# Two matrices or six beside each row tile: a repacked first stage of a two-branch mixer kernel

## Chip, cores and metric

The kernel runs on all 8 cores of one Trainium2 chip. Each core computes 256 of the 2048 rows of the sequence by itself; nothing is exchanged between cores. The metric is the device time of the slowest core in microseconds (us).

## What is computed

The reference, cut to its core (D is 1024, heads are 64 wide, 16 query heads share 2 key/value heads, windows are two chunks of 64 rows):

```python
h = rms_norm(x, norm_pre)
xa, b, c, za, q, k, v, zb, ga, gb = split(h @ w_in)        # w_in: 1024 x 8448
u_a = b * causal_conv3(c * xa) * silu(za)
u_b = sliding_window_attention_with_sinks(q, k, v, sinks) * silu(zb)
merged = sigmoid(ga) * (u_a @ w_proj_a) + sigmoid(gb) * (u_b @ w_proj_b)
x = x + rms_norm(merged @ w_out, norm_post)
```

All is float32. Products are made to that accuracy from rounded halves: each operand is split into a high and a low part (fp32r), and each product is three matmuls, high by high, high by low and low by high.

## The kernel before

**Pieces.** The weights come from memory in pieces of 128x1024 (512 KB), each split by ScalarE (ACT) into `w_hi` (L572) and by VectorE (DVE) into `w_lo` (L766). Raw pieces have 5 slots, split pieces a ring of 8. SyncE (SP) issues all the loads in one queue, in order; before piece p it waits until piece p-5 is split (L340).

**Jobs.** One job is a column tile of 128 outputs (or, later, a row tile of 512), that is 8 row tiles k of 128 inputs, 3 matmuls each, in one PSUM bank. v and k are made over 320 tokens (own and halo), the other column tiles over 258. A chunk of four column tiles (`q` 0 to 3, `zb` 0 to 3, `xa`, `c`, ...) reads the same four pieces, two row tiles in each. Its first job waits for each piece in turn. Jobs run in the order of `CHUNKS`; what ACT and DVE do between them is written out by job number: `HI_BESIDE` and `LO_BESIDE` name the pieces split beside a job, `DRAINED_BESIDE` and `SPLIT_BESIDE` the results taken out of PSUM.

**Head.** The transposed rows come as 8 tiles of 128x320, packed with v's and k's columns into five transfers (0, 1, 2-3, 4-5, 6-7), 2308 KB in all. TensorE (PE) first runs 10 warming multiplications (L491), then jobs 0 and 1 (v, k) side by side: per row tile 6 matmuls of 320 columns. q's four tiles follow side by side (jobs 2 to 5), and then `zb` 0 and 1 side by side (6, 7); the others run one after the other. SP issues the five head transfers, pieces 2, 3, 4, then the plain rows of x (two of 512 KB and the halo of 256 KB) and then pieces 5 and on.

**Row norm.** The normalising factor is applied to results, so it is late: ACT squares the x rows (L624), DVE adds epsilon (L853), POOL takes the power (L1051), PE spreads it over partitions (`norm_spread`, L479 and L484) inside q's jobs, after row tile 5, ACT copies it (L732), and DVE then drains v (L865) and k (L867). Until v and k are drained their banks are held.

**In this kernel** the six jobs 0 to 5 have banks 0 to 3, 6 and 7; the spread factor goes to bank 5 and v's transposition to bank 4. Jobs 6 and later go round banks 0 to 3.

Of the kernel before, what the change touches and what calls it, by code (L numbers as in the profile page):

```python
# [162 lines left out]
def build_program():
# [41 lines left out]
    stage = sb("stage", [P, HEAD_AT[-1]])  # L205
    gpre = stage[:, 0:KT]

    def xt(k):
        begin = HEAD_PARTS[HEAD_PART[k]][0]
        at = KT + begin * (TH + KV) + (k - begin) * TH  # L210
        return stage[:, at:at + TH]

    def kv_raw(n):
        begin, end = HEAD_PARTS[n]
        at = KT + begin * KV + end * TH
        return stage[:, at:at + (end - begin) * KV]

    def kv_split(ring, n):
        begin, end = HEAD_PARTS[n]
        p = begin * KV_PIECES // KT  # L220
        return ring[:, p, begin * KV - p * PIECE:end * KV - p * PIECE]
# [111 lines left out]
    with ctx, nc.Block() as block:  # L333

        @block.sync
        def _(sp):
# [26 lines left out]
        def _(pe):  # L363
# [7 lines left out]
            def channel_tile(j, k, tokens, wide=WIDE):  # L371

                first, n = JOBS[j][2:]
                per = PIECE // wide
                p = first + k // per
                if n == 0 and p >= KV_PIECES and k % per == 0:

                    pe.wait_ge(wlo_ready, p + 1)
                if j == 0 and k == HEAD_PARTS[HEAD_PART[k]][0]:

                    pe.wait_ge(*kv_signal(HEAD_PART[k], part_lo_ready, wlo_ready))
                if j == 0:

                    pe.wait_ge(hlo_ready, k + 1)
# [742 lines left out]
```

## Time and profile before

| what | value |
|---|---|
| runs, us | 290.86, 310.25, 289.75; median 290.86 |
| profiled execution, us | 291.28 |
| its span, slowest core (3), us | 289.5; the eight cores 285.8 to 289.5 |
| PE busy | 277.6 us (96%) |
| DVE busy | 194.0 us (67%) |
| ACT busy | 165.8 us (57%) |
| DMA, mean over the span | 178 GB/s |

The profiled execution's time is 1.8 us above its span. Spans are from the first to the last instruction of one core. All times below count from the start of that core's span. A matmul's recorded end is modelled, and successive matmuls overlap in the records; the distance between starts is the rate.

### The profile page before, as it was taken

Reading aid. Unit: us, or ns where it says so; the run is one execution under the profiler, and the core shown is the slowest. Engines: PE = TensorE matmul, PEld = TensorE weight load, DVE = VectorE, ACT = ScalarE, POOL = GpSimd, SP = SyncE. Lnnn points to the kernel's source line nnn. Section 1 sums busy time; section 2 is a strip of 40 time slices with the busy share of each in tenths; the row PEclk is TensorE's granted clock in tenths of the full one; section 3 lists DMA queues with packets and bytes.
Section 4 is the critical chain, followed back from the end, with each engine's and each line's share of the span. In section 5 each row is a group of like instructions: output and inputs, shape, how many; then the busy total and the mean of one; then the engine's idle time right before and its main releaser. Section 6 shows DMA issues by size and latency. Waiting matters only on the chain.

```text
span 289.5 us, 5483 instructions; the slowest of 8 cores (285.8 to 289.5 us)
## 1 busy us (share of the span) xinstructions
PE 277.6 (96%) x1866; PEld 258.0 (89%) x1866; DVE 194.0 (67%) x274; ACT 165.8 (57%) x297; POOL 3.1 (1%) x12
## 2 busy tenths in 40 slices
PE   7697999999999999999999999999999999999992
PEld 7687999999999999999999988888888888888891
DVE  2642988869968867878787666594883574479142
ACT  4636967367556628739646779659753615526020
POOL 1001000000000000000000000000000000000000
PEclk9799999999999999999999999999999999999998
DMA  6998679957726652564845442655655538523021
GB/s 172 304 299 307 184 250 186 322 163 204 221 84 208 196 178 87 207 200 102 275 155 147 147 145 74 217 168 185 231 203 162 208 126 305 162 75 144 1 75 72
DMA packets 14651, 51.76 MB, mean 179 GB/s; under 512 B 1760, under 2 KB 1760, under 8 KB 14624
## 3 DMA queue, kind: packets, MB, share of 16 engines
q1 hardware_dynamic: 14480, 51.39, 56.2%
q8 instruction: 16, 0.26, 0.4%
q14 instruction: 11, 0.09, 0.1%
q10 hardware_dynamic: 144, 0.02, 0.0%
HBM read 50.35 MB, written 1.05 MB: 178 GB/s over the span
## 4 chain that ended last, share of the span: by engine, by line
PE 88%; DMA 6%; SPq 2%; ACT 1%; issue 0%; DVE 0%; POOL 0%; DVEq 0%; POOLq 0%; ACTq 0%
PE bank L368 84%; DMA x_rows<-x_own 6%; PE bank L434 1%; PE bank L446 1%; SPq L341 1%; SPq L344 1%; PE bank L471 1%; ACT gates L624 0%; ACT gate_b L624 0%; POOL x_rstd L1051 0%; PE bank L479 0%; DVE x_rows L1033 0%; SPq L348 0%; DVEq L333 0%; POOLq L333 0%
## 5 line engine op out<-in xcount | busy, mean ns | idle before, releaser
L766 DVE TENSOR_TENSOR w_lo<-w_raw,w_hi 128x1024 fp32r<-128x1024 f32 x88 | 105.7, 1220 | 32.4 <-ACT w_hi L572 32.2
L368 PE MATMUL bank<-h_hi,w_hi 128*128 128x258 f32 (+1 forms) x400 | 114.7, 287 | 2.7 <-DVE w_lo L761 2.2
L368 PE MATMUL bank<-h_lo,w_hi 128*128 128x258 f32 (+1 forms) x400 | 113.9, 285 | 0.0
L368 PE MATMUL bank<-h_hi,w_lo 128*128 128x258 f32 (+1 forms) x400 | 113.7, 284 | 0.0
L572 ACT ACTIVATE w_hi<-w_raw 128x1024 fp32r<-128x1024 f32 x88 | 88.6, 1050 | 16.8 <-PE bank L368 8.8
L368 PEld LDWEIGHTS bank<-h_hi,w_hi 128*128 128x128 f32 x400 | 76.0, 190 | 3.1 <-issue 3.1
L368 PEld LDWEIGHTS bank<-h_lo,w_hi 128*128 128x128 f32 x400 | 76.0, 190 | 0.0
L368 PEld LDWEIGHTS bank<-h_hi,w_lo 128*128 128x128 f32 x400 | 76.0, 190 | 0.0
L368 PE MATMUL bank<-w_hi,ua_hi 128*128 128x512 f32 (+1 forms) x72 | 26.7, 371 | 0.0
L368 PE MATMUL bank<-w_hi,ua_lo 128*128 128x512 f32 (+1 forms) x72 | 26.4, 366 | 0.0
L368 PE MATMUL bank<-w_lo,ua_hi 128*128 128x512 f32 (+1 forms) x72 | 26.3, 366 | 0.0
L586 ACT ACTIVATE probs<-probs,negm,q_scale 128x128 f32<-128x128 f32 x32 | 15.4, 484 | 17.3 <-DVE negm L788 17.3
L368 PE MATMUL bank<-w_hi,h_hi 128*128 128x512 f32 x64 | 25.1, 392 | 0.0
L368 PE MATMUL bank<-w_lo,h_hi 128*128 128x512 f32 x64 | 25.0, 390 | 0.0
L368 PE MATMUL bank<-w_hi,h_lo 128*128 128x512 f32 x64 | 25.0, 390 | 0.0
L368 PEld LDWEIGHTS bank<-w_hi,ua_hi 128*128 128x128 f32 x72 | 13.6, 189 | 2.3 <-issue 0.3
L368 PEld LDWEIGHTS bank<-w_hi,ua_lo 128*128 128x128 f32 x72 | 13.6, 189 | 2.3
L368 PEld LDWEIGHTS bank<-w_lo,ua_hi 128*128 128x128 f32 x72 | 13.6, 189 | 2.1
L368 PEld LDWEIGHTS bank<-w_hi,h_lo 128*128 128x128 f32 x64 | 12.0, 188 | 2.5
L368 PEld LDWEIGHTS bank<-w_hi,h_hi 128*128 128x128 f32 x64 | 12.0, 188 | 2.3
L368 PEld LDWEIGHTS bank<-w_lo,h_hi 128*128 128x128 f32 x64 | 12.0, 188 | 2.3
L674 ACT ACTIVATE gates<-bank,half_rstd 128x512 f32<-128x512 f32 x8 | 5.5, 681 | 13.7 <-PE bank L368 13.7
(103 smaller groups left out, 286.6 us busy)
## 6 DMA issues: line engine op xcount, KB each, us to landing
w_raw<-pieces SPq DMA_DIRECT2D x88, 512.0 KB, 4.6
stage<-head SPq DMA_DIRECT2D x3, 576.0 KB, 8.5
x_rows<-x_own SPq DMA_DIRECT2D x2, 512.0 KB, 17.4
out<-x_rows SPq DMA_DIRECT2D x4, 256.0 KB, 2.1
stage<-norm_post SPq DMA_DIRECT2D x1, 512.0 KB, 9.2
stage<-head SPq DMA_DIRECT2D x1, 292.0 KB, 3.2
stage<-head SPq DMA_DIRECT2D x1, 288.0 KB, 3.5
gates<-x_halo SPq DMA_DIRECT2D x1, 256.0 KB, 18.7
```

Of the source, the lines that this page charges most:

```text
L341: sp.dma_start(w_raw[:, p % RAW, :], pieces[p]).then_inc(raw_loaded[p % RAW], 16)
L344: sp.dma_start(stage[:, HEAD_AT[n]:HEAD_AT[n + 1]], head[n]).then_inc(head_loaded[n], 16)
L368: mm = nc.tensor.matmul(dst, s, v, start=first and n == 0, stop=last and n == 2)
L434: mm = nc.tensor.matmul(scores_banks[:, c // 2, c % 2, :, :], queries[:, s % 4, c, :], keys[:, s % GROUPS, :, c * CHUNK:(c + 2) * CHUNK], ...
L446: mm = nc.tensor.transpose(bank[:, TURN_BANK, c * P:(c + 1) * P], probs[:, s % 2, c, :], ident[:, :])
L471: mm = nc.tensor.transpose(bank[:, TURN_BANK + n % 2, k * P:(k + 1) * P], merged[:, t, at:at + P], ident[:, :])
L572: A.activation(w_hi[:, p % RING, :], w_raw[:, p % RAW, :], ACT.Copy).then_inc(whi_ready, 1)
L586: A.activation(probs[:, s % 2, c, :], probs[:, s % 2, c, :], ACT.Exp, bias=negm[:, c:c + 1], scale=q_scale[:, c:c + 1], accum_out=esum[:, ...
L674: A.activation(tanh_wide[:, t, :], job_bank(j), ACT.Tanh, scale=half_rstd[:, t:t + 1]).then_inc(frees(j), 1)
L766: V.tensor_tensor(w_lo[:, p % RING, :], w_raw[:, p % RAW, :], f(w_hi[:, p % RING, :]), ALU.subtract).then_inc(wlo_ready, 1)
```

## The change

The head becomes nine transfers: the first has row tile 0 of the transposed rows with v's and k's columns of it (292 KB), the second q's four column tiles of row tile 0 (256 KB), and seven more have one row tile each with all six column tiles (544 KB each); 4356 KB in all. Each is split in one ACT and one DVE instruction (768 columns for the last seven). v, k and q 0 to 3 are now six jobs run side by side over each row tile, in 18 matmuls per tile; for tile 0 v's and k's high parts are multiplied before their low parts are there.

The staging area and the raw slots are now one tensor, `early`, in which the head lies over four of the five raw slots. A slot's first load waits for a count of split head parts (`RAW_FIRST`). Worked out from the constants, the slots' counts are 7, 8, 9, 9, 9, and the first piece to be loaded after the head (piece 6) takes slot 4.

SP's order is: nine head parts, the four `zb` pieces 6 to 9, x's rows and halo, piece 10 and on. `zb` 0 and 1 (jobs 6, 7, side by side) use banks 4 and 5. The spreading of the norm moves behind job 8 into bank 6, v's transposition behind job 10. The squares stand on ACT at jobs 2 and 4, behind the splits of pieces 6 to 9; the copies of q stand between them. On ACT piece 12 is split at job 7, ahead of the tanh of `zb` 0 and 1, and piece 13 at job 8, behind that tanh.

```diff
@@ -47,20 +47,26 @@
 PIECE = 1024
 RAW, RING = 5, 8
 
-KV_PIECES = 2
-KV = PIECE * KV_PIECES // KT
-HEAD_PARTS = [(0, 1), (1, 2), (2, 4), (4, 6), (6, 8)]
-HEAD_AT = [KT + begin * (TH + KV) for begin, _ in HEAD_PARTS] + [KT + KT * (TH + KV)]
-HEAD_AT[0] = 0
-HEAD_PART = [n for n, (begin, end) in enumerate(HEAD_PARTS) for _ in range(begin, end)]
-PIECE_ENDS = [end * KV_PIECES % KT == 0 for _, end in HEAD_PARTS]
-
-ROWS_BEFORE = 5
+
+HEAD_JOBS = 6
+HEAD_COLS = HEAD_JOBS * P
+HEAD_PIECES = KT * HEAD_COLS // PIECE
+
+
+HEAD_PARTS = [(0, 0, 2 * P), (None, 2 * P, HEAD_COLS)] + [(k, k * HEAD_COLS, (k + 1) * HEAD_COLS) for k in range(1, KT)]
+HEAD_AT = [0]
+for tile, begin, end in HEAD_PARTS:
+    HEAD_AT.append(HEAD_AT[-1] + (tile is not None) * TH + end - begin + (tile == 0) * KT)
+STAGE = 7 * PIECE // 2 + KT
+RAW_AT = STAGE + D
+RAW_FIRST = [sum(at < RAW_AT + (slot + 1) * PIECE for at in HEAD_AT[:-1]) for slot in range(RAW)]
+
+ROWS_BEFORE = 10
 WARM = 10
 CHANNEL_MAJOR = ("q", "zb", "xa", "c", "za", "b")
 CHUNKS = (
...
@@ -94,28 +100,28 @@
 
 JOB_BANKS = 4
 TURN_BANK, SCORE_BANK, VALUE_BANK = 4, 5, 6
-EARLY_BANKS = (0, 1, 2, 3, VALUE_BANK, VALUE_BANK + 1)
-EARLY = len(EARLY_BANKS)
-JOB_BANK = [EARLY_BANKS[j] if j < EARLY else (j - EARLY) % JOB_BANKS for j in range(len(JOBS))]
+EARLY_BANKS = (0, 1, 2, 3, VALUE_BANK, VALUE_BANK + 1, TURN_BANK, SCORE_BANK)
+EARLY = HEAD_JOBS
+JOB_BANK = [EARLY_BANKS[j] if j < len(EARLY_BANKS) else (j - EARLY) % JOB_BANKS for j in range(len(JOBS))]
 
 
 DRAINED_WITH = [j + (kind in CHANNEL_MAJOR and n % 2 == 0) for j, (kind, _, _, n) in enumerate(JOBS)]
 RELEASE = [(JOB_BANK[last], sum(DRAINED_WITH[i] == i and JOB_BANK[i] == JOB_BANK[last] for i in range(last + 1)))
            for last in DRAINED_WITH]
 
-SIDE_BY_SIDE = {jobs[0]: jobs for jobs in (range(0, FIRST_JOB[1]), range(FIRST_JOB[1], EARLY), range(EARLY, EARLY + 2))}
-
-NORM_JOB = 2
-DRAINED_BESIDE = {0: [], 1: [], NORM_JOB: [0, 1], NORM_JOB + 1: [2, 3]}
-DRAINED_BESIDE.update((j, [j]) for j in range(NORM_JOB + 2, len(JOBS)))
-
-
-SPLIT_BESIDE = {**DRAINED_BESIDE, NORM_JOB: [], NORM_JOB + 1: [3, 1], 5: [], 11: [11, 5]}
-
-
-NORM_AFTER = 5
-
-TURN_V_AFTER = EARLY
+SIDE_BY_SIDE = {jobs[0]: jobs for jobs in (range(0, EARLY), range(EARLY, EARLY + 2))}
+
+NORM_JOB, NORM_AFTER = EARLY, EARLY + 2
+MEAN_JOB = EARLY - 1
+SQUARES_AT = {2: (0, 1), 4: (1, NT + 1)}
+DRAINED_BESIDE = {j: [] for j in range(EARLY)}
+DRAINED_BESIDE.update((j, [j]) for j in range(EARLY, len(JOBS)))
+DRAINED_BESIDE[NORM_JOB] = [0, 1]
+
+
+SPLIT_BESIDE = {**DRAINED_BESIDE, NORM_JOB: [], 1: [3], 3: [5], 8: [1]}
+
+TURN_V_AFTER = 10
 
 
...
@@ -139,25 +145,25 @@
 
 
 
-FIRST_COUNTS = {1: (3, 1), 2: (1, 3, 0, 0)}
+FIRST_COUNTS = {1: (4, 0, 0, 0, 0, 0), 2: (2, 1, 1, 0)}
...
@@ -290,10 +295,17 @@
         return ap.bitcast(f32)
 
 
-    def kv_signal(n, part_ready, piece_ready):
-
-        ends = sum(PIECE_ENDS[:n + 1])
-        return (piece_ready, ends) if PIECE_ENDS[n] else (part_ready, n + 1 - ends)
+    def raw_slot(p):
+
+        return (p - HEAD_PIECES - 1) % RAW
+
+    def raw_turn(p):
+
+        return sum(raw_slot(o) == raw_slot(p) for o in range(HEAD_PIECES, p + 1))
+
+    def wlo_count(p):
+
+        return p + 1 - HEAD_PIECES
 
     def job_bank(j):
         return bank[:, JOB_BANK[j], :]
...
 
-                if p >= RAW:
-                    sp.wait_ge(wlo_ready, p - RAW + 1)
-                sp.dma_start(w_raw[:, p % RAW, :], pieces[p]).then_inc(raw_loaded[p % RAW], 16)
+                if raw_turn(p) == 1:
+                    sp.wait_ge(part_lo_ready, RAW_FIRST[raw_slot(p)])
+                else:
+                    sp.wait_ge(wlo_ready, wlo_count(p - RAW))
+                sp.dma_start(w_raw[:, raw_slot(p), :], pieces[p - HEAD_PIECES]).then_inc(raw_loaded[raw_slot(p)], 16)
 
             for n in range(len(HEAD_PARTS)):
-                sp.dma_start(stage[:, HEAD_AT[n]:HEAD_AT[n + 1]], head[n]).then_inc(head_loaded[n], 16)
-            for p in range(KV_PIECES, ROWS_BEFORE):
+                sp.dma_start(early[:, HEAD_AT[n]:HEAD_AT[n + 1]], head[n]).then_inc(head_loaded[n], 16)
+            for p in range(HEAD_PIECES, ROWS_BEFORE):
                 load(p)
             for t in range(NT):
                 sp.dma_start(x_rows[:, t, :], x_own[t]).then_inc(rows_loaded[t], 16)
@@ -351,7 +365,7 @@
                 load(p)
                 if p == 2 * RING:
 
-                    sp.wait_ge(wlo_ready, KV_PIECES)
+                    sp.wait_ge(part_lo_ready, len(HEAD_PARTS))
                     sp.dma_start(gpost[:, :], norm_post.to_broadcast([P, D])).then_inc(gpost_loaded, 16)
             for n, (t, begin, end) in enumerate(STORED_PARTS):
 
...
+                pe.wait_ge(hhi_ready, 1)
+                pe.wait_ge(part_hi_ready, 1)
+                nc.tensor.matmul(v_to, v_w[0], v_h[0], start=True, stop=False)
+                nc.tensor.matmul(k_to, k_w[0], k_h[0], start=True, stop=False)
+
+                pe.wait_ge(hlo_ready, 1)
+                nc.tensor.matmul(v_to, v_w[0], v_h[1], start=False, stop=False)
+                nc.tensor.matmul(k_to, k_w[0], k_h[1], start=False, stop=False)
+
+                pe.wait_ge(part_lo_ready, 1)
+                nc.tensor.matmul(v_to, v_w[1], v_h[0], start=False, stop=False)
+                nc.tensor.matmul(k_to, k_w[1], k_h[0], start=False, stop=False)
+
+                pe.wait_ge(part_lo_ready, 2)
+                for j in range(2, HEAD_JOBS):
+                    three(*head_tile(j, 0), True, False)
+
+            def head_jobs():
+
+                head_first()
+                for k in range(1, KT):
+
+                    pe.wait_ge(hlo_ready, k + 1)
+                    pe.wait_ge(part_lo_ready, k + 2)
+                    for j in range(HEAD_JOBS):
+                        mm = three(*head_tile(j, k), False, k == KT - 1)
+                        if k == KT - 1:
+                            mm.then_inc(job_done, 1)
 
             def token_job(j, first, t, halves, at):
                 for k in range(KT):
                     if t == 0 and k % 2 == 0:
 
-                        pe.wait_ge(wlo_ready, first + k // 2 + 1)
+                        pe.wait_ge(wlo_ready, wlo_count(first + k // 2))
                     mm = three(job_bank(j), [u[:, k, at + t * P:at + (t + 1) * P] for u in halves],
                                [piece_tile(w, first, k, slice(0, WIDE)) for w in (w_hi, w_lo)], k == 0, k == KT - 1)
...
@@ -414,6 +457,7 @@
             def values_turned():
 
                 pe.wait_ge(*drained(JOB["v", 0]))
+                pe.wait_ge(*drained(EARLY + 1))
                 for c in range(NC):
...
@@ -475,13 +519,14 @@
             def norm_spread():
 
                 pe.wait_ge(xrs_ready, 1)
+                pe.wait_ge(*drained(EARLY - 1))
                 for n, (begin, end) in enumerate(BLOCKS):
-                    mm = nc.tensor.matmul(bank[:, SCORE_BANK, begin:end], x_rstd[:, n:n + 1].to_broadcast([P, P]),
+                    mm = nc.tensor.matmul(bank[:, VALUE_BANK, begin:end], x_rstd[:, n:n + 1].to_broadcast([P, P]),
                                           ident[:, 0:end - begin], start=True, stop=True)
 
                 pe.wait_ge(twin_ready, 1)
                 for n in range(2):
-                    mm = nc.tensor.matmul(bank[:, SCORE_BANK, TH + n:TH + NC:2], twin[:, n, :], x_rstd[:, 0:NT],
+                    mm = nc.tensor.matmul(bank[:, VALUE_BANK, TH + n:TH + NC:2], twin[:, n, :], x_rstd[:, 0:NT],
                                           start=True, stop=True)
                 mm.then_inc(rstd_spread, 1)
...
@@ -514,6 +559,8 @@
 
                     pe.wait_ge(ublo_ready, PAIRS // 2)
                     token_job(j, first, n, (ub_hi, ub_lo), 0)
+                if j == NORM_AFTER:
+                    norm_spread()
                 if j == TURN_V_AFTER:
                     values_turned()
...
 
-            def kv_hi(n):
-
-                A.activation(kv_split(w_hi, n), kv_raw(n), ACT.Copy).then_inc(
-                    kv_signal(n, part_hi_ready, whi_ready)[0], 1)
+            def head_hi(n):
+
+                A.activation(head_split(w_hi, n), head_raw(n), ACT.Copy).then_inc(part_hi_ready, 1)
 
             def split_hi(p):
-                act.wait_ge(raw_loaded[p % RAW], 16 * (p // RAW + (p % RAW >= KV_PIECES)))
+                act.wait_ge(raw_loaded[raw_slot(p)], 16 * raw_turn(p))
                 if p >= RING:
                     act.wait_ge(job_done, FIRST_JOB[PIECES[p - RING] + 1])
-                A.activation(w_hi[:, p % RING, :], w_raw[:, p % RAW, :], ACT.Copy).then_inc(whi_ready, 1)
+                A.activation(w_hi[:, p % RING, :], w_raw[:, raw_slot(p), :], ACT.Copy).then_inc(whi_ready, 1)
 
             def copy_low(s):
 
...
@@ -680,22 +727,16 @@
             act.dma_start(consts[:, :], small).then_inc(consts_loaded, 16)
             act.wait_ge(pool_set, 2)
             A.activation(half_rstd[:, :], mhalf[:, :], ACT.Copy)
-            for k in range(KT):
-                n = HEAD_PART[k]
+            act.wait_ge(pool_set, 3)
+            for n, (k, _, _) in enumerate(HEAD_PARTS):
 
                 act.wait_ge(head_loaded[n], 16)
-                A.activation(h_hi[:, k, :], xt(k), ACT.Copy, scale=gpre[:, k:k + 1]).then_inc(hhi_ready, 1)
-                if k == HEAD_PARTS[n][0]:
-                    kv_hi(n)
-            for p in HI_BESIDE[-1]:
-                split_hi(p)
-
-            act.wait_ge(pool_set, 3)
+                if k is not None:
+                    A.activation(h_hi[:, k, :], xt(k), ACT.Copy, scale=gpre[:, k:k + 1]).then_inc(hhi_ready, 1)
+                head_hi(n)
             act.wait_ge(consts_loaded, 16)
 
             for j, (kind, tile, first, n) in enumerate(JOBS):
-                if j == NORM_JOB - 2:
-                    x_norm()
                 if j in MAX_AT:
                     copy_low(MAX_AT[j])
                 if j in EXP_AT:
@@ -726,13 +767,15 @@
                     merged_hi(0, 1)
                 if kind == "gb" and tile == (1, 0):
                     merged_hi(0, 0)
-                if j == NORM_JOB:
-
-                    act.wait_ge(rstd_spread, 1)
-                    A.activation(rstd[:, :], bank[:, SCORE_BANK, 0:TH], ACT.Copy).then_inc(rstd_ready, 1)
+                if j in SQUARES_AT:
+                    x_norm(*SQUARES_AT[j])
                 for p in HI_BESIDE[j]:
                     split_hi(p)
                 if j == NORM_JOB:
+
+                    act.wait_ge(rstd_spread, 1)
+                    A.activation(rstd[:, :], bank[:, VALUE_BANK, 0:TH], ACT.Copy).then_inc(rstd_ready, 1)
+                if j == NORM_JOB + 1:
                     norm_forms()
                 if j in PROBS_AT:
```

## Rows read from the trace of the kernel before

**Rows 1.** The cores: span and mean granted TensorE clock of each.

```profile
core 0: 285.8 us, clock 0.994
...
core 3: 289.5 us, clock 0.990
```

**Rows 2.** Waits of PE, core 3, first 60 us: total, times, longest.

```profile
PE bank L368 <- DVE w_lo L761: 2.2, 1, 2.2
...
PE bank L479 <- POOL x_rstd L1051: 1.6, 1, 1.6
PE bank L368 <- DVE w_lo L766: 0.6, 1, 0.6
```

**Rows 3.** The chain that ended last, core 3: start us, us, what, instructions.

```profile
6.50 18.47 DMA x_rows<-x_own
...
25.05 0.82 ACT gate_b L624
...
28.67 0.85 PE bank L479 x6
...
29.92 8.68 PE bank L368 x72
...
39.04 17.15 PE bank L368 x144
```

**Rows 4.** The same chain of core 0.

```profile
26.28 8.69 PE bank L368 x72
...
35.41 17.15 PE bank L368 x144
```

**Rows 5.** Timeline, core 3, PE: start us, us, operation, idle before and releaser.

```profile
1.97 4.61 PE L491 MATMUL bank<-ident 128*128 128x128 f32 x20 [1.97 <-POOL ident L1043]
6.23 0.61 PE L368 MATMUL bank<-h_hi,w_hi 128*128 128x320 f32 x1
...
7.15 0.31 PE L368 MATMUL bank<-h_hi,w_hi 128*128 128x320 f32 x1
...
8.33 0.31 PE L368 MATMUL bank<-h_hi,w_lo 128*128 128x320 f32 x1
10.81 0.60 PE L368 MATMUL bank<-h_hi,w_hi 128*128 128x320 f32 x1 [2.18 <-DVE w_lo L761]
```

**Rows 6.** Stretches, core 3: stretch, length, busy PE, PEld, DVE, ACT, POOL, clock, DMA.

```profile
10.00:13.00 3.00, 2.19 (x8) 2.22 (x9) 2.35 (x5) 2.10 (x5) 0.00 (x0) 0.59 1.01 334
```

**Rows 7.** Timeline, core 3, ACT and DVE: the operations that the change repeats or moves.

```profile
8.69 0.56 ACT L687 ACTIVATE h_hi<-stage 128x320 fp32r<-128x320 f32 x1 [2.67 <-DMA stage<-head]
9.16 0.61 ACT L565 ACTIVATE w_hi<-stage 128x512 fp32r<-128x512 f32 x1
...
9.87 0.69 DVE L761 TENSOR_TENSOR w_lo<-stage,w_hi 128x512 fp32r<-128x512 f32 x1
...
28.39 1.06 ACT L572 ACTIVATE w_hi<-w_raw 128x1024 fp32r<-128x1024 f32 x1 [0.21 <-DMA w_raw<-pieces]
...
33.74 1.20 ACT L655 ACTIVATE queries<-bank 64x512 fp32r<-64x512 f32 x2
...
39.00 1.23 DVE L766 TENSOR_TENSOR w_lo<-w_raw,w_hi 128x1024 fp32r<-128x1024 f32 x1
...
42.04 0.69 DVE L875 TENSOR_TENSOR gates<-bank,rstd 128x512 f32<-128x512 f32 x1
...
42.82 0.63 ACT L663 ACTIVATE gates<-gates 128x512 f32<-128x512 f32 x1 [1.20 <-DVE gates L875]
```

**Rows 8.** Timeline, core 3, ACT: first instructions after three landings.

```profile
4.39 0.56 ACT L687 ACTIVATE h_hi<-stage 128x320 fp32r<-128x320 f32 x1 [1.33 <-DMA stage<-head]
...
22.20 1.06 ACT L624 ACTIVATE gate_b<-x_rows 128x1024 f32<-128x1024 f32 x1 [0.98 <-DMA x_rows<-x_own]
...
25.05 1.06 ACT L624 ACTIVATE gate_b<-x_rows 128x1024 f32<-128x1024 f32 x1 [1.70 <-DMA x_rows<-x_own]
```

**Rows 9.** Timeline, core 0, ACT: the two landings of x rows.

```profile
18.83 1.06 ACT L624 ACTIVATE gate_b<-x_rows 128x1024 f32<-128x1024 f32 x1 [0.16 <-DMA x_rows<-x_own]
...
20.99 1.06 ACT L624 ACTIVATE gate_b<-x_rows 128x1024 f32<-128x1024 f32 x1 [1.01 <-DMA x_rows<-x_own]
```

**Rows 10.** DMA issue at 29.6 us, core 3, alone in its queue: KB, us to landing.

```profile
w_raw<-pieces SPq DMA_DIRECT2D x1, 512.0 KB, 3.8
```

More of the change, by code:

```diff
@@ L61 @@
 CHUNKS = (
-    [("kv", 0)]
-    + [(kind, 0) for kind in ("q", "zb", "xa", "c", "za", "b")]
+    [("kvq", 0)]
+    + [(kind, 0) for kind in ("zb", "xa", "c", "za", "b")]
     + [(kind, 1) for kind in ("xa", "c", "za", "b", "q", "zb")]
@@ L75 @@
     FIRST_JOB.append(len(JOBS))
-    if kind == "kv":
-        JOBS += [("v", 0, first, 0), ("k", 0, first, 1)]
-        PIECES += [chunk] * 2
+    if kind == "kvq":
+        JOBS += [("v", 0, first, 0), ("k", 0, first, 1)] + [("q", n, first, n) for n in range(4)]
+        PIECES += [chunk] * HEAD_PIECES
     elif kind in TOKEN_MAJOR:
@@ L136, with splits @@
 GATES = [(kind, tile) for kind, tile, _, n in JOBS if kind in ("za", "zb") and n % 2 == 1]
-FIRST_COUNTS = {1: (3, 1), 2: (1, 3, 0, 0)}
+FIRST_COUNTS = {1: (4, 0, 0, 0, 0, 0), 2: (2, 1, 1, 0)}
 HI_COUNTS = {4: (1, 2, 1, 0), 2: (2, 2)}
 LO_COUNTS = {4: (0, 2, 1, 1), 2: (1, 3)}
-def splits(counts, ahead):
-    beside = {j: [] for j in range(-1, len(JOBS))}
+def splits(counts):
+    beside = {j: [] for j in range(len(JOBS))}
     for chunk in range(1, len(CHUNKS) + 1):
@@ L152, in splits @@
         jobs = range(FIRST_JOB[chunk - 1], FIRST_JOB[chunk])
-        for j, n in zip(jobs, FIRST_COUNTS.get(chunk, counts[len(jobs)])):
-            beside[j - ahead * (chunk in FIRST_COUNTS)] += pieces[:n]
+        for j, n in zip(jobs, FIRST_COUNTS.get(chunk, counts[len(jobs)] if len(jobs) in counts else ())):
+            beside[j] += pieces[:n]
             pieces = pieces[n:]
     return beside
-HI_BESIDE = splits(HI_COUNTS, 1)
-LO_BESIDE = splits(LO_COUNTS, 0)
+HI_BESIDE = splits(HI_COUNTS)
+LO_BESIDE = splits(LO_COUNTS)
 def build_program():
@@ L203, in build_program, with head_raw, head_split @@
     y = gate_b[:, :, :].rearrange("p k n -> p (k n)").rearrange("p (t d) -> p t d", t=NT)
-    stage = sb("stage", [P, HEAD_AT[-1]])
-    gpre = stage[:, 0:KT]
+    stage = early[:, 0:STAGE]
+    gpre = early[:, 0:KT]
     def xt(k):
[L209 to L221, printed above, removed]
+        n = [tile for tile, _, _ in HEAD_PARTS].index(k)
+        at = HEAD_AT[n] + (k == 0) * KT
+        return early[:, at:at + TH]
+    def head_raw(n):
+        begin, end = HEAD_PARTS[n][1:]
+        return early[:, HEAD_AT[n + 1] - (end - begin):HEAD_AT[n + 1]]
+    def head_split(ring, n):
+        begin, end = HEAD_PARTS[n][1:]
+        return ring[:, 0:HEAD_PIECES, :].rearrange("p r n -> p (r n)")[:, begin:end]
     v_turned, k_normed = stage[:, 0:TH], stage[:, TH:2 * TH]
@@ L233, in build_program @@
     x_rows = sb("x_rows", [P, NT, D])
-    gpost = stage[:, HEAD_AT[-1] - D:]
+    gpost = early[:, STAGE:RAW_AT]
     consts = sb("consts", [P, CW * KT + PAIRS + 1])
@@ L369, in three, with channel_tile @@
                 return mm
-            def channel_tile(j, k, tokens, wide=WIDE):
+            def channel_tile(j, k, tokens):
                 first, n = JOBS[j][2:]
[L374 to L384, printed above, removed]
+                if n == 0 and k % 2 == 0:
+                    pe.wait_ge(wlo_ready, wlo_count(first + k // 2))
                 cols = slice(n * P, (n + 1) * P)
-                return three(job_bank(j)[:, 0:tokens.stop - tokens.start],
-                             [piece_tile(w, first, k, cols, wide) for w in (w_hi, w_lo)],
+                return three(job_bank(j)[:, 0:tokens.stop - tokens.start], [piece_tile(w, first, k, cols) for w in (w_hi, w_lo)],
                              [h[:, k, tokens] for h in (h_hi, h_lo)], k == 0, k == KT - 1)
@@ L617, in merged_hi, with x_norm @@
                              scale=0.5).then_inc(mhi_ready, 1)
-            def x_norm():
-                for n, rows in enumerate([x_rows[:, t, :] for t in range(NT)] + [halo_rows]):
+            def x_norm(begin, end):
+                for n, rows in list(enumerate([x_rows[:, t, :] for t in range(NT)] + [halo_rows]))[begin:end]:
                     act.wait_ge(rows_loaded[n], 16)
@@ L1104, in lay_out @@
         own = padded[core * T:core * T + TH].T.reshape(KT, P, TH).transpose(1, 0, 2)
-        kv = np.concatenate(list(pieces[:KV_PIECES]), axis=1).reshape(P, KT, KV)
-        head = [np.concatenate([own[:, begin:end].reshape(P, -1), kv[:, begin:end].reshape(P, -1)], axis=1)
-                for begin, end in HEAD_PARTS]
+        head = [np.concatenate(([] if k is None else [own[:, k]]) + [kvq[:, begin:end]], axis=1)
+                for k, begin, end in HEAD_PARTS]
         head[0] = np.concatenate([by_partition(a["norm_pre"][0]), head[0]], axis=1)
```

65 lines of the change are left out of this document (36 added, 29 removed).

## The prediction, made before the changed kernel was run

> **What bounds the kernel now.** I read the cores first: spans lie between 285.8 us (core 0) and 289.5 us (core 3), the slowest [rows 1]. Then the waits of PE: on core 3 the engine, 96% busy by the page, waits for work in three places, all in the first 30 us: 2.2 us for a low part of the head, 0.6 us for a piece and 1.6 us for the norm [rows 2]. After that it never waits. So the change can only move time in the first 50 us, and everything behind is a fixed rest. The chain shows where it begins: after the norm's spreading come 72 matmuls from 29.92, and a run of 144 from 39.04 [rows 3]. 144 in 17.15 us is 0.119 us each for 258 tokens. Three jobs (72) into that run, at 39.04 + 8.58 = 47.6, job 10 ends, and 289.5 - 47.6 = 241.9 us remain. On core 0 the same point is 35.41 + 8.58 = 44.0 [rows 4], and 285.8 - 44.0 = 241.8 remain. Two cores agree to 0.1 us. I therefore ask one thing: when does job 10 end after the change, with v's transposition, which moves behind it? That transposition is the 0.44 us between 38.60 (29.92 + 8.68) and 39.04 [rows 3]; before, it is already in the 47.6.
>
> **Start.** PE's first product stands at 6.23, where the warming multiplications end (from 1.97, recorded as 4.61 us) [rows 5]. They are kept, so multiplying high parts early gains nothing here: 0, and at best the few tenths between DVE's last part and 6.23. Eight starts between 7.15 and 8.33 give 0.147 us for a matmul of 320 tokens [rows 5]. Six of those follow for row tile 0 (to about 7.6, as in the first six before), then q's twelve by 0.119, 1.4 us, to 9.1. Their 256 KB lie where the second transfer lay and cost nothing if landed and split by 7.6; a late one costs up to 0.5 us.
>
> **Row tile 1.** Before, PE waits from 8.64 to 10.81 for the third transfer, which landed just before ACT's 8.69 (8.6) [rows 5, 7]. The queue's content up to there was 1156 KB; after the change it is 292 + 256 + 544 = 1092 KB, so I take a landing at 8.5. From landing to product took 2.2 us with 512 columns. A split of 1024 columns costs 1.06 against 0.61 us on ACT and 1.23 against 0.69 on DVE [rows 7], so 768 columns add 0.22 and 0.27, and the chain is 2.7 us. PE goes on at 11.2: idle 2.1 us in place of 2.2. The clock behind this gap is an open size: on core 3 it was 0.59 in the stretch from 10 to 13 [rows 6], level 1.2 GHz for most of it, after the engine had stood idle for 2.2 us. Some cores show it, others don't, and the mean clocks of 0.994 and 0.990 hint at which. I cost it at 0 on a core like 0 and 1.5 us on one like 3.
>
> **Row tiles 1 to 7** are 7 x (6 x 0.147 + 12 x 0.119) = 7 x 2.31 = 16.2 us of PE. DMA: the head's 4356 KB are exactly what lay in the queue up to the first x rows before (2308 + 3 x 512 + 512), and these landed at 22.1 on core 3 and 18.75 on core 0 [rows 8, 9]. The last part is therefore ready for PE at 24.8 or 21.4, ahead of its turn at 25.1 or later. ACT needs 1.4 us and DVE 1.5 us per part, under PE's 2.31, so they hide. The head ends at 11.2 + 16.2 = 27.4 on core 0 and 28.9 with the slower clock. This is the gain of the change: before, q waited for pieces and the norm here (0.6 + 1.6 us on core 3), now neither is between.
>
> **The queue behind the head.** This is where I expect it to be lost. SP waits for all nine parts to be split before it issues piece 6, since the count for slot 4 is 9. Everything is queued behind that wait: pieces 7 to 9, x's rows, the halo, piece 10 and on. Split ends 2.45 us after the last landing: 21.2 on core 0, 24.55 on core 3. A piece alone in the queue takes 3.8 us [rows 10], so piece 6 lands at 25.1 or 28.45, and is ready after 0.1 + 1.06 + 0.1 + 1.23 + 0.2 = 2.7 us [rows 7], at 27.8 or 31.15. Stall: 0.4 or 2.25 us. The pieces behind come at the rate of a full queue. From the first landing (just before 4.39, 292 KB) to the second x rows (25.0 on core 3 [rows 8], 20.9 on core 0 [rows 9], the same first one assumed) 4576 KB, 8.94 pieces, took 20.7 or 16.6 us: 2.31 or 1.86 us for a piece. The trace has no refill of an empty queue this deep, so these are my two ends. PE needs only 1.43 us for a piece with two jobs on it, so pieces 7 to 9 each stall it, by 0.5 or 0.9 us. `zb` 0 and 1 (5.7 us) end at 34.8 or 39.5, job 8 at 37.7 or 42.4. (With an empty DMA in view, the Trainium skill, page "DMA: Bandwidth & Descriptors", section "Anatomy of one DMA — SWDGE (gpsimd) path", states a fixed 2.0 us and bytes/436e3 us per transfer: an estimate by it is 3.2 us for 512 KB. The 3.8 us of the trace is for another issuing path, and on 8 loading cores; by the page's figure everything from here is 0.6 us earlier. The row decides. The page's section "Rules for kernel authors" would have the transfer issued early, so that the fixed cost lies under compute; the wait for the ninth part is against it.)
>
> **The norm.** On ACT the order is hi of piece 9 (landing 30.7 or 35.4, so done 31.9 or 36.5), q copies 1.2 [rows 7], first squares, q copies, second squares. The x rows land at 34.4 or 40.0 (second). The second squares begin at 35.5 or 40.1, and from such a start to PE's spreading it took 28.67 - 25.05 = 3.6 us [rows 3]: 39.1 or 43.7. PE is done with job 8 at 37.7 or 42.4, so it stalls 1.4 or 1.3 us, about the old 1.6. The spreading itself takes 29.92 - 28.67 = 1.25 us [rows 3], as before: to 40.4 or 44.9. Job 9 to 43.2 or 47.8.
>
> **Piece 13.** Job 10 reads pieces 10 to 13 at once. ACT splits 13 only behind the tanh of `zb` 0 and 1, that waits for DVE's product with the spread factor, and that stands behind v's and k's draining and the low part of piece 12. For core 0: factor copied after hi of piece 11, at 40.8; low part of 11 to 41.6; v and k (0.4 each) to 42.5; low part of 12 to 43.7; gates product 0.69 [rows 7] to 44.4; tanh 0.63 to 45.1; high part to 46.1; low part to 47.4; PE 47.6. PE wants it 18 matmuls into job 10, at 43.2 + 2.15 = 45.4: stall 2.2. Job 10 ends at 48.3, v's transposition at 48.75. On core 3, landings every 2.31 us put piece 13 at 50.4, ready at 53.1, job 10's end at 53.8 and the transposition's at 54.3.
>
> **Sum.** Core 0: 48.75 against 44.0, +4.75, span 290.6. Core 3: 54.3 against 47.6, +6.7, span 296.2. With the 1.8 us around the span: 292.4 and 298.0. The slow rate of core 3 hangs on a few late landings, so I take the middle for the slowest core, 295.2. The profiled execution (291.28) lies 0.4 us above the median of the runs shown (290.86); taking that off, **295 us**, 1.4% more. Within 2% a measurement of this kernel can hardly tell a difference from none.
>
> **Rivals.**
> A (forecast, 0.57): emptied queue, three small stalls, norm and piece 13: 292 to 296.7.
> B (0.27), slower by over 2%: refill at 2.31 us a piece on the worst core. The place is pieces 7 to 13, the price 298.0; one more stretch at 1.2 GHz behind the 2 us stall at piece 13, where nothing absorbs it, adds 1.5 to 299.5. For it: core 3's landings and its clock after an idle of the same length [rows 6]. Against it: core 0. It decides when a piece takes more than some 2.2 us (292.4 at 1.86 and 298.0 at 2.31, in a straight line).
> C (0.14), as fast or a little faster: the queue refills ahead of PE and the norm and piece 13 are ready in time. Then core 3 has 28.9 + 5.72 + 2.86 + 1.25 + 5.72 + 0.44 = 44.9 against 47.6, that is 288.6, less the 0.4: 288. Against it: piece 13's chain counts 7.2 us from the end of the spreading even on core 0, and PE gives it 5.0.
> D (0.02), over 2% faster (below 285): the 2.1 us gap at row tile 1 would have to go too; nothing in the change shortens it. That the six jobs side by side bring no cover at all, with PE starved between parts, belongs to B: it needs parts 0.3 us later than the same bytes landed before.
>
> **Range.** C's upper half down to 290 and B up to 299.5 leave out less than 2 in 10. Chances: faster 0.02, same 0.70 (A and C and B's lowest part), slower 0.28.
>
> **What would show it.** In the changed profile: no wait of PE between row tiles 2 and 7; SP's wait for `part_lo_ready` of 9, and DMA idle for some 4 us after 20; ACT waiting for piece 6; PE waits for low parts of pieces 6 to 9; the spreading waiting for POOL by 1 to 2 us near 40; and a wait of about 2 us for piece 13's low part inside job 10. Wrong would be: a refill with a piece every 1.3 us, or a head whose parts land later than the same bytes before.

## The result and the profile after

The changed kernel is slower: against the kernel before, with a median of 291.03 us in six runs, the ratio is **1.0224 (1.0179 to 1.027)**. Of its own six runs, whose plain median is 308.31 us, four, and one of the six before (310.25 us), were in a slower state of the chip in which some cores' clock is held lower: the ratio rests on the two others, 295.99 and 297.63 us, and such runs, and the half of the chip (cores 0 to 3 or 4 to 7) in which it shows, are left out of all comparisons below. The mean of these two, 296.8, over the mean of the five others before, 290.65, is 1.021. The kernel is slower beyond doubt; whether by more than 2% stays open, as the interval lies on both sides.

First the cores of the changed kernel (span, mean granted clock):

```profile
core 0: 293.2 us, clock 0.986
...
core 3: 292.5 us, clock 0.989
...
core 6: 294.3 us, clock 0.985
```

Against [rows 1], core 0 lost 7.4 us and core 3 3.0: the loss isn't one core's, and the slowest is now core 6. The waits of PE on core 6:

```profile
PE bank L382 <- DVE w_lo L808: 3.0, 4, 2.2
PE bank L382 <- DVE w_lo L804: 2.6, 2, 2.2
...
PE bank L524 <- POOL x_rstd L1093: 1.2, 1, 1.2
```

The gap at the head (L804) and the wait for the norm (L524) are near what they were in [rows 2]: the longest at the head is 2.2 us as there, the norm's 1.2 against 1.6. Core 0 before had no wait for the norm at all. New are four waits for pieces (L808), 3.0 us: 0.20, 0.30 and 0.34 for pieces 7 to 9 and 2.19 for piece 13. The chain says what stands behind them (start, us, what):

```profile
21.26 0.33 SPq L355
...
21.68 6.43 DMA early<-pieces
...
30.66 12.12 DMA early<-pieces
...
49.05 1.07 PE bank L382 x6
50.13 0.85 PE bank L462 x4
50.98 9.60 PE bank L382 x72
```

SP issues piece 6 at 21.26 us and from there to 42.8 the chain is mostly transfers; before, it had left them at 25 us [rows 3]. How SP was held shows in its own waits, and what it did to the DMA engines in the stretches (columns as in [rows 6]):

```profile
SPq L354 <- DVE w_lo L808: 29.1, 12, 6.7
SPq L352 <- DVE w_lo L804: 15.4, 1, 15.4
```

```profile
16.00:19.00 3.00, 3.00 (x25) 3.00 (x25) 2.51 (x5) 2.53 (x5) 0.00 (x0) 1.00 0.57 209
19.00:22.00 3.00, 3.00 (x26) 3.00 (x25) 2.25 (x4) 1.11 (x2) 0.00 (x0) 1.00 0.00 0
22.00:25.00 3.00, 3.00 (x25) 3.00 (x24) 0.00 (x0) 0.00 (x0) 0.00 (x0) 1.00 0.85 214
...
46.00:49.70 3.70, 1.51 (x13) 1.33 (x12) 2.02 (x3) 3.34 (x6) 0.00 (x0) 1.00 1.00 209
49.70:53.10 3.40, 3.40 (x18) 3.40 (x17) 2.45 (x6) 0.76 (x2) 0.00 (x0) 0.50 1.00 234
```

SP stands 15.4 us at the count of nine parts. In 19 to 22 us the mean busy share of the DMA engines, the last column but one, is 0.00: three microseconds in which PE is at full work and the shared resource that it will want next does nothing. The last row is the half clock (0.50, that is 1.2 GHz) behind the last wait. Then ACT, and DVE, on core 6, a timeline of each (start, us, operation, idle before and releaser):

```profile
25.73 1.06 ACT L618 ACTIVATE w_hi<-early 128x1024 fp32r<-128x1024 f32 x1 [5.62 <-DMA early<-pieces]
...
36.77 1.06 ACT L670 ACTIVATE gate_b<-x_rows 128x1024 f32<-128x1024 f32 x1
...
42.92 1.06 ACT L618 ACTIVATE w_hi<-early 128x1024 fp32r<-128x1024 f32 x1 [0.63 <-DMA early<-pieces]
...
46.00 0.63 ACT L710 ACTIVATE gates<-gates 128x512 f32<-128x512 f32 x1 [1.48 <-DVE gates L917]
46.54 1.04 ACT L618 ACTIVATE w_hi<-early 128x1024 fp32r<-128x1024 f32 x1
```

```profile
45.23 0.68 DVE L917 TENSOR_TENSOR gates<-bank,rstd 128x512 f32<-128x512 f32 x1
47.68 1.23 DVE L808 TENSOR_TENSOR w_lo<-early,w_hi 128x1024 fp32r<-128x1024 f32 x1 [1.77 <-ACT w_hi L618]
```

ACT has nothing for 5.6 us until piece 6. Piece 13 is the 46.54: behind the tanh of 46.00, which is behind DVE's 45.23. And PE:

```profile
11.20 0.38 PE L382 MATMUL bank<-h_hi,w_hi 128*128 128x320 f32 x1 [2.20 <-DVE w_lo L804]
...
40.50 0.85 PE L524 MATMUL bank<-ident,x_rstd 128*128 128x128 f32 x6 [1.25 <-POOL x_rstd L1093]
49.05 0.36 PE L382 MATMUL bank<-h_hi,w_hi 128*128 128x258 f32 x1 [2.19 <-DVE w_lo L808]
```

### The profile page after: what moved, and what is told of

The parts are those of the page before. It is cut to its first block, busy times and chain, and to the rows that moved or that the text cites. A ratio compares the mean times of both kernels' runs of the same rounds, so it can differ in the third digit from the quotient of the medians.

```text
span 294.3 us, 5480 instructions; the slowest of 8 cores (291.5 to 294.3 us)
## 1 busy us (share of the span) xinstructions
PE 279.6 (95%) x1866; PEld 259.0 (88%) x1866; DVE 194.4 (66%) x274; ACT 166.5 (57%) x297; POOL 3.1 (1%) x12
## 4 chain that ended last, share of the span: by engine, by line
PE 81%; DMA 11%; DVE 2%; ACT 2%; issue 1%; SPq 1%; DVEq 0%; POOLq 0%; ACTq 0%
PE bank L382 78%; DMA early<-pieces 6%; DMA early<-head 4%; PE bank L478 1%; PE bank L490 1%; ACT w_hi L618 1%; SPq L358 1%; DVE w_lo L808 1%; PE bank L515 1%; DVE w_lo L804 1%; PE bank L462 0%; DVE x_rows L1075 0%; ACT w_hi L612 0%; DVE gates L917 0%; DVEq L345 0%
## 5 line engine op out<-in xcount | busy, mean ns | idle before, releaser
L808 DVE TENSOR_TENSOR w_lo<-early,w_hi 128x1024 fp32r<-128x1024 f32 x84 | 100.9, 1220 | 38.5 <-ACT w_hi L618 38.4
L618 ACT ACTIVATE w_hi<-early 128x1024 fp32r<-128x1024 f32 x84 | 84.7, 1049 | 19.6 <-DMA early<-pieces 10.5
L632 ACT ACTIVATE probs<-probs,negm,q_scale 128x128 f32<-128x128 f32 x32 | 15.4, 483 | 17.2 <-DVE negm L830 17.2
```

Source lines behind the costliest of these rows:

```text
L618: A.activation(w_hi[:, p % RING, :], w_raw[:, raw_slot(p), :], ACT.Copy).then_inc(whi_ready, 1)
L632: A.activation(probs[:, s % 2, c, :], probs[:, s % 2, c, :], ACT.Exp, bias=negm[:, c:c + 1], scale=q_scale[:, c:c + 1], accum_out=esum[:, ...
L808: V.tensor_tensor(w_lo[:, p % RING, :], w_raw[:, raw_slot(p), :], f(w_hi[:, p % RING, :]), ALU.subtract).then_inc(wlo_ready, 1)
```

## Experiments

The ratios are against the kernel before on the same chip. Beside them stands a second number that the one slowest core moves less: the core median, that is the median span over the comparable cores of all runs of a kernel (12 to 68 spans for a changed kernel, 88 to 164 for the kernel before). For the kernel before it was 287.25 us beside e1 to e4, 287.2 beside e5 to e8 and 287.9 beside e9 and e10. For the changed kernel it is 292.95, +5.7 if set against the 287.25 of the other series.

**e1: no wait ahead of piece 6.** Theory: the emptied queue costs. Rival: the norm and the order on ACT and DVE.

```diff
                 if raw_turn(p) == 1:
-                    sp.wait_ge(part_lo_ready, RAW_FIRST[raw_slot(p)])
+                    if raw_slot(p) < RAW - 1:
+                        sp.wait_ge(part_lo_ready, RAW_FIRST[raw_slot(p)])
```

> The changed kernel without SP's wait ahead of piece 6, whose raw slot the head doesn't touch; pieces 7 to 9 keep their waits for 7, 8 and 9 split parts. Theory (the emptied queue is what costs): piece 6 lands near 20.6 us in place of 25 to 26, the pieces behind follow without a gap every 1.9 us, piece 13 lands near 38 in place of 45; no wait of PE for pieces 6 to 9; the spreading of the norm near 37 in place of 41; one stall of 1.5 us is left at piece 13. Spans 3 to 4 us under the changed kernel's, ratio to the kernel before 1.005 (0.998 to 1.012). Rival (the norm and the order on ACT and DVE bound it, the same bytes being behind): only the first stall of 0.4 to 1 us goes, ratio 1.018 to 1.02.

Measured: 1.009 (1.0067 to 1.0112), core median 289.05, +1.8. One wait taken away gives back 3.9 of 5.7 us. The 5.7 is from another chip; e2 and e3 below differ by the same edit on one chip, and there it is 292.75 against 289.05, 3.7 us. e1's core 3, waits of PE and stretches:

```profile
PE bank L383 <- DVE w_lo L809: 1.4, 1, 1.4
PE bank L383 <- DVE w_lo L805: 1.3, 1, 1.3
PE bank L525 <- POOL x_rstd L1094: 0.8, 1, 0.8
```

```profile
19.00:22.00 3.00, 3.00 (x26) 3.00 (x25) 2.65 (x6) 2.50 (x4) 0.00 (x0) 1.00 0.92 240
22.00:25.00 3.00, 3.00 (x26) 3.00 (x25) 1.92 (x2) 1.06 (x1) 0.00 (x0) 1.00 0.86 217
```

The DMA share in 19 to 22 us is 0.92 in place of 0.00. Of the four waits for pieces one is left, 1.4 us, at piece 13; the norm's wait is 0.8. The theory holds, its numbers too. The spans also show what the clock costs once PE is not late: cores 1 and 5, which had the half clock near 12 us, took 290.4 and 290.5 us, core 2, which had it from 45 us, behind its wait at piece 13, 291.1, the five others 288.1 to 288.8.

**e2: piece 13 ahead of the tanh**, in the changed kernel.

```diff
-FIRST_COUNTS = {1: (4, 0, 0, 0, 0, 0), 2: (2, 1, 1, 0)}
+FIRST_COUNTS = {1: (4, 0, 0, 0, 0, 0), 2: (2, 2, 0, 0)}
```

> The changed kernel with piece 13 split beside job 7, directly behind piece 12 and ahead of the tanh of zb 0 and 1, on ACT and on DVE. Theory (emptied queue): piece 13 only lands near 45 us, so it is ready near 48 in place of 49: 1 us gained, ratio 1.018. Rival (order on ACT and DVE): the whole stall of 2.2 us at piece 13 goes, ratio 1.014 or less.

Measured: 1.0232 (1.0197 to 1.0268), core median 292.75: nothing gained. Both were wrong. The theory had piece 13's landing in the way, and it was not: PE has no wait at piece 13 left on any core. But the gain that the rival promised is not there. In the changed kernel's profile only five of the eight cores had that wait (0.68 to 2.36 us), and on five cores of this one a new wait stands two jobs on, at job 12 (PE, core 3):

```profile
52.27 0.36 PE L382 MATMUL bank<-h_hi,w_hi 128*128 128x258 f32 x1 [0.98 <-DVE gates L917]
```

**e3: both edits.**

> Both edits together: no wait ahead of piece 6, and piece 13 ahead of the tanh. Theory: with the queue full the order on ACT is what is left, so now the second edit is worth its full 1.5 us: no wait of PE for a piece between row tile 2 and job 14, job 10 and v's transposition end near 44 us, ratio 0.997 (0.990 to 1.003). Rival (the six jobs side by side cost by themselves, through the gap at row tile 1 and the clock): it stays over 1.008.

Measured: 1.0089 (1.0059 to 1.0118), core median 289.05: the same as e1. The 1.5 us at piece 13 are gone, and on core 3 1.24 us stand at job 12. PE, then DVE:

```profile
48.30 0.36 PE L383 MATMUL bank<-h_hi,w_hi 128*128 128x258 f32 x1 [1.24 <-DVE gates L918]
```

```profile
45.45 1.99 DVE L957 TENSOR_TENSOR keys<-early,keys 64x320 fp32r<-64x320 f32 x4 [1.12 <-ACT keys L692]
47.46 0.69 DVE L918 TENSOR_TENSOR gates<-bank,rstd 128x512 f32<-128x512 f32 x1
```

Job 12 needs bank 2, which holds `zb` 2 until DVE's product at 47.46 drains it, and that product stands behind the keys' low parts. The stall was turned into another wait on the same engine.

**e4: the wait alone, in the kernel before.** It leaves everything else as it was.

```diff
+            sp.wait_ge(hlo_ready, KT)
             for p in range(KV_PIECES, ROWS_BEFORE):
                 load(p)
```

> The kernel before, with one wait added: SP issues piece 2 only when all eight row tiles of the head are split (near 15 us), which empties the queue as the change does. Theory: piece 2 lands near 19 us in place of 14, everything behind it 5 us later, the norm spread near 30 to 31 in place of 25 to 28: ratio 1.016 (1.010 to 1.022). Rival (what is lost in the changed kernel comes from its layout, and a wait of SP is made good by the queue's spare bandwidth within a few pieces): under 1.006.

Measured: 1.0228 (1.0202 to 1.0255), core median 293.45, +6.2. As much as the whole change. On its core 0 ACT gets piece 2 here:

```profile
18.18 1.06 ACT L573 ACTIVATE w_hi<-w_raw 128x1024 fp32r<-128x1024 f32 x1 [4.57 <-DMA w_raw<-pieces]
```

It is more than I expected (1.016), though piece 2 came no later than said. What I had left out is the clock: on all eight cores it was the half for one or two periods of 3.4 us behind the idle of 2.6 to 6.3 us. A period is 1.7 us of work, and the excess is 2.0 us; that fits, and no run separates it. The rival is out: a queue held back is not made good by spare bandwidth.

**e5: e3 with the keys behind the gate of `zb` 2 and 3.**

```diff
-SPLIT_BESIDE = {**DRAINED_BESIDE, NORM_JOB: [], 1: [3], 3: [5], 8: [1]}
+SPLIT_BESIDE = {**DRAINED_BESIDE, NORM_JOB: [], 1: [3], 3: [5], 8: [], 9: [9, 1]}
```

(with DVE's first product for `xa` waiting for the keys' low parts, whose source it overwrites).

> The kernel of e3 with the split of the keys moved from job 8 to job 9 on ACT and from job 9 to job 10 on DVE, behind the gate of zb 2 and 3. Theory (what e3 removed at piece 13 came back as a wait of job 12 for its bank, since the product that drains zb 2 and 3 stood behind the keys): the 0.9 to 1.3 us near 48 us go, no wait of PE behind the norm's spreading, undisturbed cores near 287.5 us, ratio 1.004 (1.000 to 1.008). Rival (the slowest core is set by the half clock that some cores get behind the first gap, and not by these waits): 1.008 or more, with the slowest cores those that show the half clock near 12 us.

One comparable run, of 292.05 us, so there is no ratio. Core median 289.25: no gain over e1 or e3. The wait near 48 us is gone on every core, so that part of the theory holds; the time isn't. One thing speaks for the rival: of the four comparable cores of the profile the slowest, core 7 with 289.6 us, is the one with the half clock near 12 us (the others took 288.0 to 288.5). Its core 6, PE and DVE:

```profile
67.91 0.36 PE L383 MATMUL bank<-h_hi,w_hi 128*128 128x258 f32 x1 [0.77 <-DVE w_lo L809]
```

```profile
61.34 1.23 DVE L809 TENSOR_TENSOR w_lo<-early,w_hi 128x1024 fp32r<-128x1024 f32 x1 [2.23 <-ACT w_hi L619]
...
63.09 0.68 DVE L1046 TENSOR_TENSOR v_lo<-bank,v_hi 128x512 fp32r<-128x512 f32 x1
...
66.54 1.23 DVE L809 TENSOR_TENSOR w_lo<-early,w_hi 128x1024 fp32r<-128x1024 f32 x1
```

PE is now ahead of DVE and waits for it 20 us later. The kernel before had no such wait: its core 3 waits for nothing between 30 and 100 us.

**e6: e5 with row tile 1 in two transfers** (288 KB for v and k, 256 KB for q), and PE's waits for the split parts changed to match.

```diff
-HEAD_PARTS = [(0, 0, 2 * P), (None, 2 * P, HEAD_COLS)] + [... for k in range(1, KT)]
+HEAD_PARTS = [(0, 0, 2 * P), (None, 2 * P, HEAD_COLS), (1, HEAD_COLS, HEAD_COLS + 2 * P),
+              (None, HEAD_COLS + 2 * P, 2 * HEAD_COLS)] + [... for k in range(2, KT)]
```

> e5 with row tile 1 sent in two transfers as row tile 0 is (288 KB for v and k, 256 KB for q). Theory (the gap before row tile 1 is one of arrival: row tile 2 can't start before 13.2 us in either): PE's one gap of 2 us becomes two, near 8 and near 12, of about the same sum, row tile 2 starts at the same time, typical spans unchanged within 0.3 us. Rival (the size of the transfer makes the gap): row tile 2 starts 0.8 to 1 us earlier, and all spans are that much shorter. Open beside both: whether the clock falls less often behind two short gaps.

Measured: 1.0059 (1.0024 to 1.0094), core median 288.35, 0.9 us under e5. PE on its core 6:

```profile
10.81 0.36 PE L384 MATMUL bank<-h_hi,w_hi 128*128 128x258 f32 x1 [0.56 <-DVE w_lo L808]
13.15 0.38 PE L384 MATMUL bank<-h_hi,w_hi 128*128 128x320 f32 x1 [0.67 <-DVE w_lo L808]
```

Row tile 2 starts at 13.15, as the theory has it (13.2), so the size of the transfer is not what makes the gap. None of the eight cores of its profile, and none of e10's, showed the half clock near 12 us. In the ten other profiles 26 of 80 cores did, in each at least one. That fits the 0.9 us (and the 0.8 between e9 and e10), and nothing else in the traces does; no run holds the clock fixed, so it isn't shown to be the whole of it.

**e7: e5 with the x rows first in the queue** (`ROWS_BEFORE = 6`).

> e5 with the x rows and the halo ahead of the zb pieces in SP's queue. Theory (PE is hit by whatever is last in the queue): the spreading no longer waits for the squares, but pieces 6 to 9 land near 25, 27, 29 and 31 us, PE waits 0.4 to 0.5 us for each, and the norm is spread 1 us later than in e5: ratio 0.003 above e5. Rival (the norm is the bound): 0.003 below e5.

No run of it is comparable (the 1.0604 on record is formed from three runs of 307.7 to 308.1 us, which are not); the core median is 290.1 (12 spans), 0.9 us over e5. PE on its core 3:

```profile
29.08 0.36 PE L383 MATMUL bank<-h_hi,w_hi 128*128 128x258 f32 x1 [2.16 <-DVE w_lo L809]
38.79 0.85 PE L525 MATMUL bank<-ident,x_rstd 128*128 128x128 f32 x6 [0.84 <-POOL x_rstd L1095]
```

The norm is spread 1.8 us later than on e5's core 6 (36.97). The theory's sign and size hold, the way there does not: it had a wait of 0.4 to 0.5 us at each of four pieces, and there is one of 2.16 us at the first. That the norm's wait stays, I had not expected either. So this part of the change, the rows behind `zb`'s pieces, is right by itself.

**e8: e5 without the early products of row tile 0.**

> e5 without the early high-part products of row tile 0: v and k wait for all their low parts, as before the change. Both theories of the start: the warming multiplications end at 6.2 us and bound the first product, so nothing changes (within 0.002 of e5). Rival: the first product comes up to 0.5 us later and this shows in all that follows.

Core median 289.3 against 289.25, one comparable run of 292.24 us against 292.05. Nothing, as both theories said. On cores 2, 5 and 6 PE does wait 0.26 to 0.40 us near 6.4 for its first low part; the median shows nothing of it. Its core 0:

```profile
1.97 4.61 PE L538 MATMUL bank<-ident 128*128 128x128 f32 x20 [1.97 <-POOL ident L1088]
6.23 0.61 PE L383 MATMUL bank<-h_hi,w_hi 128*128 128x320 f32 x1
```

**e9: e5 with v's low part three jobs earlier on DVE.**

```diff
-                if j == TURN_V_AFTER + 5:
+                if j == TURN_V_AFTER + 2:
```

> e5 with the low part of the transposed v taken three jobs earlier on DVE (beside job 12, not 15). In e5 PE had a wait of 0.8 us near 68 us for a piece's low part, in a stretch in which DVE is busy without a break, and v's low part (0.68 us, near 63 us) stands in it; the kernel before has it at 40 us. Theory (what PE wins in the first stage is given back where DVE is late): the wait near 68 us shrinks by 0.5 to 0.7 us, spans of undisturbed cores 287.4 in place of 288.0, ratio 1.003 (1.000 to 1.007). Rival (DVE is fed by landings and PE there, not by its own queue): the wait near 68 stays.

Measured: 1.0058 (1.0035 to 1.0082), core median 289.8 against 287.9, +1.9: no gain to be seen over e5's +2.05. PE on its core 2:

```profile
56.69 0.36 PE L383 MATMUL bank<-h_hi,w_hi 128*128 128x258 f32 x1 [0.38 <-DVE w_lo L809]
68.83 0.36 PE L383 MATMUL bank<-h_hi,w_hi 128*128 128x258 f32 x1 [0.47 <-DVE w_lo L809]
```

The wait near 68 us shrank from 0.77 to 0.47, less than I said, and a wait of 0.38 us came at 56.7. Their sum, 0.85, is about the old one. I had expected DVE to be busy there without a break, and it isn't: in e5 it stands idle for 2.23 us ahead of its split at 61.34, waiting for ACT's high part, and for 2.23 us ahead of the same split at 62.86 here. ACT makes that part behind the exponentials of the softmax, which wait for DVE's row maxima. v's low part now stands ahead of the row maxima, so DVE has less to do behind its idle time (4.6 us in place of 5.2 to the start of the split that PE waits for), but the idle time itself comes later.

**e10: e6 and e9 together.**

> e6 with the same edit: all four repairs and row tile 1 in two transfers. Theory: 0.5 us under e6, undisturbed cores 287.4, ratio 1.002 (0.998 to 1.006): level with the kernel before and not ahead of it, because the gap before row tile 1 or 2 and the stall at the norm (0.8 us) are left. Rival (the six tiles side by side are worth the wait that q had before): under 0.998.

Measured: 1.0034 (1.0012 to 1.0056), core median 289.0 against 287.9, +1.1. As the theory had it: the best of these, level with the kernel before within 2% and, by the interval, still slower. The rival, under 0.998, is out.

## Why the prediction was right, and where it was not

Forecast 295 us, +1.4%; measured +2.24% (+1.8 to +2.7), the two runs 296.0 and 297.6. The sign, the range and the mechanism held: the emptied queue, the waits behind it and the late piece 13. The size was too small. That the kernel is over 2% slower had a chance of 0.28, and the measurement leaves it open.

**The rest is fixed:** nearly. From the first scores (the matmuls behind job 13) to the end it was 289.5 - 56.19 = 233.3 us on core 3 before (39.04 + 17.15 [rows 3]) and is 294.3 - 60.58 = 233.7 on core 6 (50.98 + 9.60), 0.4 to 0.5 more than on cores 3 and 0 before. In e5 there are waits for DVE in it besides, near 68 us. I took it as a constant of PE; in e5, where PE is some 6 us earlier, it isn't.

**Start:** 0 was right (e8). **Row tile 1:** 11.2 us with a gap of 2.1; measured 11.20 and 2.20. **Row tiles 2 to 7:** no wait of PE between 11.20 and 30 on core 6, as said. **Issue of piece 6:** 21.2; measured 21.26.

**Refill:** 3.8 us to the first landing and 1.86 to 2.31 us a piece. Measured on core 6, from issue at 21.26 to just before 25.73, 4.4 us; piece 12 landed just before 42.92, eight and a half pieces' worth of bytes later, 17.2 us: 2.0 us a piece, within the ends and nearer the fast one. By the Trainium skill, page "DMA: Bandwidth & Descriptors", section "Anatomy of one DMA — SWDGE (gpsimd) path", 2.0 us and bytes/436e3 us give an estimate of 3.2 us for a transfer issued from GpSimd. It was further off than the row's 3.8.

**Pieces 6 to 9:** 0.4 and three times 0.5 us on a core like 0. Core 6 has 0.84 us in three waits and none at piece 6, since it came to it late, behind the half clock of row tile 1; core 7, without that, has four, of 0.21 to 0.98 us, in sum 1.96.

**Norm:** spread at 39.1 to 43.7 with a stall of 1.3 to 1.4; measured 40.50 and 1.25. **Piece 13:** stall 2.2 and PE on at 47.6 on a core like 0; measured 2.19, at 49.05 on core 6, 1.45 us later, as the pieces landed later. Cores 1, 4 and 7 have no such wait. What e2 and e3 add is what lies behind it: it covers a second wait, of job 12 for its bank.

**Two terms were mis-sized, the refill and the clock.** In the sum core 0 came to a span of 290.6 us, and the slowest core of the profile took 294.3. Core 2 of the same profile tells the terms apart, since its granted clock never fell before the last microseconds; it took 292.7 us. Its chain (start, us, what):

```profile
49.00 0.96 PE bank L382 x6
49.96 0.44 PE bank L462 x4
50.40 8.57 PE bank L382 x72
58.97 0.47 PE bank L478 x4
```

v's transposition ends at 50.40 in place of 48.75, 1.65 us later, nearly all of it because piece 13 is ready at 49.00 and not at 47.6; and from the first scores on it takes 233.7 us, 0.5 more than core 0 before. Core 6 has the same 1.7 and 0.5, and 1.55 more of clock: in the stretch from 49.7 to 53.1 it was 0.50, right behind the idle of 2.19 us, where nothing absorbs it, and the same three steps took 1.07, 0.85 and 9.60 us in place of 0.96, 0.44 and 8.57. That is 3.75 in all. So of the forecast's A and B, A's waits came with B's clock.

The clock at row tile 1, to which I gave 1.5 us in the sum, shows in nothing behind the norm. Core 6 had it, near 12 us, but PE then stood 1.25 us for the norm, whose squares hang on landings. The three cores that had it (0, 5 and 6) spread the norm at 40.9, 40.9 and 40.5 us, the five others between 39.9 and 42.4. In e1, where the queue is full, it does show.

I had covered the slowest core by the middle between core 0 and core 3, 2.8 us over core 0. Late landings on one core and a clock at row tile 1 were to fill them; in their place stood landings later than core 0's sum on the other cores too (core 6 splits pieces 6 and 9 at 25.73 and 32.18, where the sum has them land at 25.1 and 30.7) and the clock behind piece 13. That the number came within 1 us of the profiled 296.0 is therefore partly luck. That core 3's landings would set the slowest core holds in one run and not in the other: in the profile core 3 is one of the faster (292.5 us), in the run of 297.63 it is the slowest, 295.7 us, with a mean clock of 0.977.

**Rival C** (as fast as before) asked for a refill ahead of PE: e1 made nearly that, and stayed 0.9% behind. I had put its price at 288 us; e1's runs are 292.1 to 292.8. A full queue still leaves the norm's wait, 0.8 us, and the one at piece 13, 1.4, which C had at nothing, and on the slowest core the half clock. The change's own gain, the waits between v, k and q, is smaller than it looks: on the other cores of the profile before they are 0.7 us or less.

## What to carry to other kernels

Here a wait in SyncE's queue held back every transfer behind it: ask for each wait what it protects, and whether the first transfer behind it needs it at all. The count was one formula for all slots; it held a slot that nothing overlapped, and 3.9 of 5.7 us hung on it. When a stall is taken out, read the same engine's next wait before counting the gain: piece 13, bank 2 and VectorE's low parts were one chain of covers, and moving work within a queue mostly chose which one PE met. And price a loss by the wait that follows it: the half clock at row tile 1 did not show while the norm was late, and made a core some 2 us longer where it was not (e1).

## What the runs showed of the hardware that was not expected

PE's granted clock fell to half for 3.4 us behind single idles of about 2 us on some cores and not on others: behind 2.19 us on core 6 of the changed kernel, not behind 2.16 us on e7's core 3. The length of the idle doesn't rank them: it did not fall behind 3.14 us on core 5 of the kernel before, and did behind 0.98 us (with 0.65 us shortly before) on its core 1. With idles of 2.6 to 6.3 us in e4 all eight cores showed it. What decides between such cores these runs leave open. Splitting the first gap in two (e6, e10) left no core of 16 with the fall there.
